# First attention of a two-layer block: key sums by a VectorE scan, probabilities turned by TensorE, the values' two parts in one stationary tile

## The edit

The scores are laid out as query by key. VectorE sums softplus over the keys in one scan per head, backwards, with a bf16 factor of 0 where a query block ends, and subtracts the sums from the scores; the split of softplus (ScalarE, GpSimd) and the suffix sums (TensorE) are gone. ScalarE takes the exponential, and ten TensorE transposes per head turn the probabilities to key by query. The high and the low part of a head's values stand side by side in one 128-column stationary tile, which makes two products instead of three; the sum of the two halves of the result is made when it is drained. `soft` and `stick` have two buffers. PSUM banks of some gate and convolution tiles, and the order of the steps on VectorE, ScalarE and GpSimd, differ too.

```diff
-        v_hi = put("v_hi", [P, TB, P], F32R)
-        v_lo = put("v_lo", [P, TB, P], F32R)
-        soft = put("soft", [P, 1280], F32)
-        sp = put("sp", [P, 1280], F32)
-        sp_hi = put("sp_hi", [P, 1280], F32R)
-        sp_lo = put("sp_lo", [P, 1280], F32R)
+        v_both = put("v_both", [P, TB, 2 * P], F32R)
+        soft = put("soft", [P, 2, 1280], F32)
+        stick = put("stick", [P, 2, 1280], F32)
+        keep = put("keep", [P, 1280], BF16)
+        av_rest = put("av_rest", [P, T], F32)
...
+        GATE_BANKS = {9: 7, 11: 2}
+        CONV_TILE_BANKS = (7, 0, 2, 3, 7, 0, 2, 3)
+        AT_BANKS = (1, 4, 5, 6, 2, 3, 1, 7)
...
# TensorE
-                for j in (0, 1, 3, 2):
-                    o = Z_COL[j]
-                    key = slice(j * P, (j + 1) * P)
-                    for t, (k, q) in enumerate(((k_hi, q_hi), (k_hi, q_lo), (k_lo, q_hi))):
+                for b in (3, 2, 0, 1):
+                    o = S_COL[b]
+                    tok, keys = slice(b * P, (b + 1) * P), slice(0, (b + 1) * P)
+                    for t, (q, k) in enumerate(((q_hi, k_hi), (q_hi, k_lo), (q_lo, k_hi))):
                         for h, r in zip(heads, rows):
-                            pe.matmul(z_of(h)[:, o:o + (TB - j) * P], k[r, key], q[r, j * P:T], start=j != 3 and t == 0, stop=False,
+                            pe.matmul(z_of(h)[:, o:o + (b + 1) * P], q[r, tok], k[r, keys], start=b != 0 and t == 0, stop=False,
                                       skip_group_check=True)
...
-            def suffix_sums(h):
+            def turn(h):
                 z = z_of(h)
-                pe.wait_ge(spl_ready, h + 1)
-                for parts in (sp_hi, sp_lo):
-                    for j in range(TB):
-                        w = slice(Z_COL[j], Z_COL[j] + (TB - j) * P)
-                        pe.matmul(z[:, w], tri[:, :], parts[:, w], start=False, stop=False, skip_group_check=True)
+                pe.wait_ge(prob_ready, h + 1)
                 for j in range(TB):
-                    for j2 in range(j + 1, TB):
-                        o = Z_COL[j] + (j2 - j) * P
-                        width = (TB - j2) * P
-                        for parts in (sp_hi, sp_lo):
-                            mm = pe.matmul(z[:, o:o + width], neg_ones[:, :], parts[:, Z_COL[j2]:Z_COL[j2] + width],
-                                           start=False, stop=False, skip_group_check=True)
-                mm.then_inc(r_ready, 1)
+                    for b in range(j, TB):
+                        o, src = Z_COL[j] + (b - j) * P, S_COL[b] + j * P
+                        mm = pe.transpose(z[:, o:o + P], stick[:, h % 2, src:src + P], ident[:, :])
+                mm.then_inc(turned, 1)
...
# weighted_values
-                    mm = products(ps[:, 7, j * P:T], v_hi[:, j, :], v_lo[:, j, :], pa_hi[:, w], pa_lo[:, w], first=j == 0)
+                    value = v_both[:, j, h % 2 * P:(h % 2 + 1) * P]
+                    pe.matmul(ps[:, 7, j * P:T], value, pa_hi[:, w], start=j == 0, stop=False, skip_group_check=True)
+                    mm = pe.matmul(ps[:, 7, j * P:T], value, pa_lo[:, w], start=False, stop=j == TB - 1, skip_group_check=True)
...
# gate(g)
-                if g > 12:
+                if g in (13, 15):
                     pe.wait_ge(m1_ready, 2 * (g - 12))
-                else:
-                    pe.wait_ge(tile_drained, CREDIT + T_G + (1 if g == 4 else g))
+                elif g == 9:
+                    pe.wait_ge(att_drained, 2)
+                elif g != 11:
+                    pe.wait_ge(tile_drained, CREDIT + T_G + {4: 1, 10: 9, 12: 11}.get(g, g))
...
# ScalarE
-            def soft_high(h):
-                act.wait_ge(sp_ready, h + 1)
-                if h:
-                    act.wait_ge(r_ready, h)
-                act.activation(sp_hi[:, :], sp[:, :], ACT.Copy).then_inc(sph_ready, 1)
             def probs(h):
-                act.wait_ge(r_ready, h + 1)
-                A.do(act.activation(z_of(h), z_of(h), ACT.Exp))
-                A.wait()
+                act.wait_ge(logp_ready, h + 1)
+                act.activation(stick[:, h % 2, :], stick[:, h % 2, :], ACT.Exp).then_inc(prob_ready, 1)
+
+            def prob_high(h):
+                act.wait_ge(turned, h + 1)
                 if h:
                     act.wait_ge(av_ready, h)
                 act.activation(pa_hi[:, :], z_of(h), ACT.Copy).then_inc(pah_ready, 1)
...
# VectorE
+            def key_sums(h):
+                if h == 0:
+                    dve.wait_ge(keep_ready, 1 + TB)
+                dve.wait_ge(sp_ready, h + 1)
+                x = stick[:, h % 2, :][:, ::-1]
+                V.do(dve.tensor_tensor_scan(x, keep[:, ::-1], x, 0.0, ALU.mult, ALU.add))
+
+            def log_probs(h):
+                x = stick[:, h % 2, :]
+                V.wait()
+                tt(x, z_of(h), x, ALU.subtract).then_inc(logp_ready, 1)
...
             def head_low(h):
-                rows = slice(64 * (h % 2), 64 * (h % 2) + 64)
+                rows, others = (slice(64 * k, 64 * k + 64) for k in (h % 2, 1 - h % 2))
                 dve.wait_ge(att_hi_done, h + 1)
-                low(b_lo[rows, CC + h // 2, :], ps[rows, 7, :], b_hi[rows, CC + h // 2, :]).then_inc(att_drained, 1)
+                V.do(low(av_rest[rows, :], ps[others, 7, :], b_hi[rows, CC + h // 2, :]))
+                V.wait()
+                tt(b_lo[rows, CC + h // 2, :], ps[rows, 7, :], av_rest[rows, :], ALU.add).then_inc(att_drained, 1)
...
# order on VectorE, head 1
             qk_low(1)
             softplus(1)
+            key_sums(1)
+            log_probs(1)
             gate_drain(5)
...
# order on VectorE, heads 2 to 7
                 softplus(h)
+                key_sums(h)
+                log_probs(h)
+                gate_drain(8 if h == 2 else 8 + h)
                 if h == 2:
+                    softplus(h + 1)
+                    key_sums(h + 1)
                     gate_drain(9)
+                    qk_low(2)
                 else:
-                    gate_drain(8 + h)
+                    softplus(h + 1)
                     conv_drain(2 * h - 8)
+                    key_sums(h + 1)
                     conv_drain(2 * h - 7)
-                softplus(h + 1)
+                    if h == 4:
+                        qk_low(3)
+                prob_low(h)
+                log_probs(h + 1)
```

More of the change, by code:

```diff
@@ L164, in two_layer_block @@
         sq_x = put("sq_x", [P, KC, T], F32)
-        tri_f = put("tri_f", [P, P], F32)
         r_exp0 = put("r_exp0", [P, TB, P], F32)
@@ L345, in two_layer_block @@
         P_COL = (0, 512, 1024, 896)
-        CONSTS = 14
+        CONSTS = 11
         OUT_BANK, PT_BANK, GATE_BANK = 0, 1, 7
@@ L565, in token_tiles @@
                     mm.then_inc(units_done, 1)
-            pe.wait_ge(consts, 6)
+            pe.wait_ge(consts, 5)
             pe.wait_ge(warm_set, 1)
@@ L605, in scores @@
                 pe.wait_ge(stage_lo, 2 * c + 2)
-                for j in (0, 1, 3, 2):
-                    o = Z_COL[j]
-                    key = slice(j * P, (j + 1) * P)
-                    for t, (k, q) in enumerate(((k_hi, q_hi), (k_hi, q_lo), (k_lo, q_hi))):
+                if heads[0] == 4:
+                    pe.wait_ge(tile_drained, CREDIT + T_G + 12)
+                if heads[0] == 6:
+                    pe.wait_ge(m1_ready, 4)
+                for b in (3, 2, 0, 1):
+                    o = S_COL[b]
+                    tok, keys = slice(b * P, (b + 1) * P), slice(0, (b + 1) * P)
+                    for t, (q, k) in enumerate(((q_hi, k_hi), (q_hi, k_lo), (q_lo, k_hi))):
@@ L610, in scores @@
                         for h, r in zip(heads, rows):
-                            pe.matmul(z_of(h)[:, o:o + (TB - j) * P], k[r, key], q[r, j * P:T], start=j != 3 and t == 0, stop=False,
+                            pe.matmul(z_of(h)[:, o:o + (b + 1) * P], q[r, tok], k[r, keys], start=b != 0 and t == 0, stop=False,
                                       skip_group_check=True)
                 for h in heads:
-                    for o in Z_COL:
+                    for b in range(TB):
+                        o = S_COL[b] + b * P
@@ L642, in weighted_values @@
                     pe.wait_ge(ln_var, 1)
-                if h >= 4:
+                if h == 2:
+                    pe.wait_ge(tile_drained, CREDIT + T_G + 10)
+                if h in (4, 6):
                     pe.wait_ge(m1_ready, 2 * (h - 4) + 1)
@@ L672, in conv_unit @@
                 pe.wait_ge(split_lo, KC + CC)
[L673 to L676, removed]
+                if i % 2 == 0:
+                    pe.wait_ge(att_drained, 4 + i)
+                half_tile(n, 0, CONV_TILE_BANKS[2 * i], c_hi, c_lo, 0).then_inc(conv_tiles, 1)
+                if i % 2 == 0:
+                    pe.wait_ge(tile_drained, CREDIT + T_G + 13 + i)
+                half_tile(n, 1, CONV_TILE_BANKS[2 * i + 1], c_hi, c_lo, 0).then_inc(units_done, 1)
             def conv_mean():
@@ L698, in _ @@
```

(146 more changed lines are left out.)

22 lines of the change are left out of this document (6 added, 16 removed).

## The program it belongs to

```python
def stick_breaking_attention(q, k, v):
    s_len = q.shape[1]
    scale = 1.0 / math.sqrt(q.shape[-1])
    outs = []
    for i in range(s_len // QBLOCK):            # QBLOCK = 128
        q0 = i * QBLOCK
        q1 = q0 + QBLOCK
        qb, kb, vb = q[:, q0:q1], k[:, :q1], v[:, :q1]
        z = jnp.einsum('bqhd,bkhd->bhqk', qb, kb) * scale
        mask = s_idx < t_idx
        log_1m = jnp.where(mask, jax.nn.log_sigmoid(-z), 0.0)
        rev_excl = lax.cumsum(log_1m, axis=3, reverse=True) - log_1m
        a = jnp.where(mask, jnp.exp(jax.nn.log_sigmoid(z) + rev_excl), 0.0)
        outs.append(jnp.einsum('bhqk,bkhd->bqhd', a, vb))
    return jnp.concatenate(outs, axis=1)
```

## Where the time went without the edit

| | before |
|---|---|
| device time, median of 3 runs | 1039.53 us (1039.51 to 1039.84) |
| span of the profiled execution | 1037.7 us |
| TensorE matmul busy | 1021.9 us (98%) |
| VectorE busy | 537.7 us (52%) |
| ScalarE busy | 463.7 us (45%) |
| GpSimd busy | 523.3 us (50%) |
| TensorE waits between 100 and 300 us | 2.5 us in all |
| granted TensorE clock | 9 tenths or more in every slice |

### Its profile

How to read it: one execution, slowest core, us unless ns; L and a number is a source line. 1 busy time by engine, 2 the same in 40 slices (tenths; PEclk the granted TensorE clock), 3 DMA queues, 4 the chain that set the end, 5 groups by cost and what they waited for, 6 DMA issues and landing times.

```text
span 1037.7 us, 13894 instructions
## 1 busy us (share of the span) xinstructions
PE 1021.9 (98%) x5163; PEld 853.4 (82%) x5163; DVE 537.7 (52%) x903; ACT 463.7 (45%) x690; POOL 523.3 (50%) x303
## 2 busy tenths in 40 slices
PE   9999999999999999999999999999999999999998
PEld 7888888788888987888888888889988778777787
DVE  6799785554362775434334311005824277675731
ACT  6222355888753453323333232223454347566540
POOL 4444565943535424444444446445286454665562
PEclk9999999999999999999999999999999999999999
DMA  7223231111142313222332233323122220111112
GB/s 252 83 99 102 82 97 51 56 62 62 61 183 83 121 44 100 101 94 88 101 101 101 83 114 103 106 102 125 60 81 82 81 74 29 61 63 41 41 61 81
DMA packets 26403, 91.12 MB, mean 88 GB/s; under 512 B 3056, under 2 KB 3184, under 8 KB 26224
## 3 DMA queue, kind: packets, MB, share of 16 engines
q1 hardware_dynamic: 26352, 90.42, 25.9%
HBM read 88.31 MB, written 2.10 MB: 87 GB/s over the span
## 4 chain that ended last, share of the span: by engine, by line
PE 82%; DVE 8%; issue 3%; POOL 3%; ACT 2%; DMA 1%; SPq 0%; DVEq 0%; POOLq 0%; ACTq 0%
PE ps L454 25%; PE ps L456 24%; PE ps L455 24%; POOL w_lo L2332 2%; DVE s L2173 1%; PE ps L914 1%; PE ps L938 1%; PE ps L631 1%; DVE resid L1983 1%; POOL sp_lo L2388 1%; PE ps L625 1%; PE ps L611 1%; DMA w_raw<-weights 1%; DVE a_lo L1666 1%; DVE sq_x L1659 1%
## 5 line engine op out<-in xcount | busy, mean ns | idle before, releaser
L2332 POOL TENSOR_TENSOR w_lo<-w_raw,w_hi 128x1024 fp32r<-128x1024 f32 x137 | 327.0, 2387 | 403.8 <-ACT w_hi L1115 351.0
L1115 ACT ACTIVATE w_hi<-w_raw 128x1024 fp32r<-128x1024 f32 x133 | 139.1, 1046 | 273.5 <-PE ps L456 273.5
L454 PE MATMUL ps<-a_hi,w_hi 128*128 128x512 f32 (+1 forms) x544 | 212.0, 390 | 3.5 <-DVE v_lo L1663 1.6
L456 PE MATMUL ps<-a_hi,w_lo 128*128 128x512 f32 (+1 forms) x544 | 207.0, 380 | 0.0
L455 PE MATMUL ps<-a_lo,w_hi 128*128 128x512 f32 (+1 forms) x544 | 206.8, 380 | 0.0
L454 PE MATMUL ps<-b_hi,w_hi 128*128 128x512 f32 x392 | 153.1, 390 | 0.8 <-POOL w_lo L2332 0.8
L456 PE MATMUL ps<-b_hi,w_lo 128*128 128x512 f32 x392 | 152.6, 389 | 0.0
L455 PE MATMUL ps<-b_lo,w_hi 128*128 128x512 f32 x392 | 152.5, 389 | 0.0
L454 PEld LDWEIGHTS ps<-a_hi,w_hi 128*128 128x128 f32 x544 | 102.3, 188 | 26.6 <-DVE v_lo L1663 2.9
L456 PEld LDWEIGHTS ps<-a_hi,w_lo 128*128 128x128 f32 x544 | 102.3, 188 | 20.2
L455 PEld LDWEIGHTS ps<-a_lo,w_hi 128*128 128x128 f32 x544 | 102.4, 188 | 18.7 <-issue 0.5
(11 more groups left out here) (347 smaller groups left out, 1804.1 us busy)
## 6 DMA issues: line engine op xcount, KB each, us to landing
w_raw<-weights SPq DMA_DIRECT2D x156, 512.0 KB, 3.3
resid<-x_t SPq DMA_DIRECT2D x8, 256.0 KB, 6.4
w_raw<-weights SPq DMA_DIRECT2D x8, 256.0 KB, 6.6
resid<-x_t SPq DMA_DIRECT2D x1, 2048.0 KB, 7.9
out_t<-out_sb SPq DMA_DIRECT2D x8, 256.0 KB, 2.0
vec<-vecs SPq DMA_DIRECT2D x1, 220.0 KB, 7.0
vec<-vecs SPq DMA_DIRECT2D x1, 4.0 KB, 1.8
```

Of the source, the lines that this page charges most:

```text
L454: pe.matmul(out, s_hi, m_hi, start=first, stop=False, skip_group_check=True)
L456: return pe.matmul(out, s_lo, m_hi, start=False, stop=last, skip_group_check=True)
L1115: act.activation(w_hi[:, k % 2, 0:width], w_raw[:, k, 0:width], ACT.Copy).then_inc(hi_ready, 1)
L2332: pool.tensor_tensor(w_lo[:, k % 2, 0:width], w_raw[:, k, 0:width], w_hi[:, k % 2, 0:width].bitcast(F32), ALU.subtract).then_inc(lo_ready, 1)
```

## Measured

The edit hardly moved the run time (+0.4%).

The changed kernel takes 1043.85 us (median of 5 runs, 1043.26 to 1044.16), the one before 1039.65 us beside it: a ratio of 1.004, 95% interval 1.0029 to 1.0051. It is 4.2 us slower, where 7.5 us faster was forecast.

What follows compares the result with a forecast made beforehand. The prediction took TensorE to bound the changed stretch: up to 18.7 us saved, 12 given back as new waits, a gain near 7.5 us. It forecast 1032 us, range 1023 to 1040.

Steps and rivals of the forecast that it cites:

- What the change saves: TensorE, first attention: 2.1 us a head, 17 us for eight heads, plus the GpSimd waits: up to 18.7 us.
- The scan's length: VectorE, each head: no row prices a scan; estimated at 2.7 us, as its feedback may cost twice as much.
- The wait before gate 6: Head 1: scan and subtraction stand ahead of gate tile 5's drain, so TensorE waits about 4 us for gate 6.
- what is given back: New TensorE waits behind VectorE's scans and subtractions return 12 of the 18.7 us saved, a gain near 7.5 us.
- heads 4 and 6: Next head's scan stands ahead of the convolution drain freeing bank 0 for gates 13 and 15: about 3 us each.
- Heads 2 and 3: TensorE waits some 2 us in these heads on the longer chain.
- The way to "slower": Scan of 4 us or more: waits grow by over 1.3 us each, VectorE limits, near 1044 us; slower given 0.11.

## Review

### Why the prediction was wrong

The forecast was 1032 us, 7.5 us faster; the kernel became 4.2 us slower.

**The main cause.** TensorE is the engine that bounds this kernel, and it now waits for VectorE. The key sums have moved from TensorE to a scan that takes VectorE 2.82 us a head, between a head's softplus and its probabilities, so that the drains and probabilities TensorE needs next come late. With the scan cut to 2 of 1280 columns, and nothing else changed, the kernel (which then leaves the sums out) took 1028.86 us, 15.0 us less than the changed kernel and 10.7 us less than the one before. So all other parts of the change together gain 10.7 us, and the scans cost 15.0. With full-length scans of a spare tile put beside the chain instead, where VectorE mostly waits, the kernel took 1035.80 us. The spare scans held VectorE longer than the real ones (31.8 against 22.6 us) and slowed GpSimd besides, so at most 6.9 of the 15.0 us come by the added load, and at least 8.1 us hang on the scan's place in the chain.

**What the change saves was right.** I took 2.72 us of suffix sums less 1.25 us of transposes and 0.65 us of values, 17 us for eight heads, and 1.7 us of waits for GpSimd. The trace after shows 1.03 us of transposes and 1.30 instead of 1.95 us of values: 8 x (1.69 + 0.65) = 18.7 us of work gone. The 2.5 us of old waits went too: 21.2 us against my 18.7, the difference mostly in the transposes.

**The scan's length was right.** I estimated 2.7 us; it took 2.82. The wait before gate 6 that I derived from it, 4 us, was 4.1. Both of its ends came some 1.1 us before where I put them, as what head 0 saves brings gate 5 forward (151.48 us, not 152.84), which I had left out: the drain started at 162.12 us and not at 163.2, and TensorE was done with head 0's values at 158.6 and not at 159.6.

**The step that failed is what is given back.** I gave back 12 us of new waits (less 18.7 that is 6.7 us and not 7.5, a slip). What came is 24.3 us: 16.9 us of waits, and some 7.4 us of matmuls at the lower clock, for which I had no term. Less the 21.2 us saved that is 3.1 of the 4.2 us; the rest lies in gaps too short for the list of waits. Part of the waits' sum was right by luck. For heads 4 and 6 I put 3 us each before gates 13 and 15; before gate 13 it was 1.3 us and before gate 15 nothing, but 4.0 us came in front of two convolution tiles, whose bank's drain stands behind the scans of heads 4 and 6: 5.3 us for 6. Heads 2 and 3, put at 2 us, waited 7.5: 3.4 before gate 9, 2.9 and 1.1 before their turns (the transposes of their probabilities). The 3.4 us I had not looked for, and they are not the scan's: they stayed at 3.4 us with the scan cut to 2 columns. Gate 9 was moved to the bank that head 1's result is drained from. ScalarE's part of that result had been put behind the first sigmoid of the convolution branch, and that sigmoid stood 7.6 us waiting for GpSimd. ScalarE's timeline of the changed kernel (start, length, instruction, idle before and whom it waited for):

```profile
187.31 0.63 ACT L1220 ACTIVATE q_raw<-q_raw 128x512 f32<-128x512 f32 x1 [7.58 <-POOL q_raw L2416]
...
189.29 0.59 ACT L1216 ACTIVATE b_hi<-ps 64x512 fp32r<-64x512 f32 x1
```

It costs the more as head 2's and 3's softplus stands behind it on ScalarE too. With this sigmoid moved behind the probabilities the waits of heads 2 and 3 went, but one of 6.4 us for a weight split on GpSimd came (GpSimd's four clamps ahead of it took 13.0 us beside VectorE's scans, 8.0 before the move), and the kernel took 1041.32 us, 2.5 us less than the changed one.

**A term was missing: the clock.** The sum priced every wait at its own length. In the traces the granted clock is 1.00 before and 0.94 after over 140 to 290 us, and behind four of the seven waits matmuls start 0.43 us apart, not 0.23, for some microseconds. The books then close: TensorE's busy time fell by 11.3 us, which is the 18.7 us of work gone less 7.4 us of slower matmuls, and its idle time grew by 15.4 us, which makes the span 4.1 us longer. The two costs do not simply add in an experiment, though. With repeated matmuls in five of the waits the clock stayed at 0.99, and the kernel took 1041.98 us, only 1.9 us less (and in three of eight runs hardly anything less), because a TensorE that comes earlier waits longer for the same chain. That run shows that the low clock comes with the waits. It doesn't show the clock as a cost of 7.4 us of its own: with five of the waits filled it gave back 1.9. The Trainium skill, "TensorE: Matmul & The Clock Gate", section "What's actually happening", says that the clock is throttled by default and that activity releases it; the trace agrees (0.43 us apart behind the 4.1 us wait, 0.23 before it).

**Order or load?** In head 1 it was order: with the drain of gate tile 5 moved ahead of the scan, the same work took 1040.35 us, 3.5 us less. In heads 4 to 7 it was the scan: cut to 2 columns, it left 0.6 of their 5.3 us of waits. Whether a better order could hide it there stays open. With the drains of gates 12 and 14 and the convolution drains moved as well, the waits only went from the drains to the turns and values (15.7 against 15.8 us in all) and the kernel took 1042.14 us. But in that order two of the scans met a weight split on GpSimd and took 4.8 us instead of 2.8, so it tells little of one in which they don't. There is little room in any case: VectorE was busy for 17.85 us of the 20 between 220 and 240 us; before it was 9.17. The changed kernel's busy time in this window, VectorE's the third number after the length:

```profile
220.00:240.00 20.00, 16.70 (x100) 13.65 (x99) 17.85 (x17) 16.62 (x18) 6.94 (x3) 1.00 0.15 54
```

VectorE's 55% of the whole span says nothing of this. The way to "slower" that I named was a scan of 4 us or more, with a kernel near 1044 us. 1043.85 us was measured, but with a scan of 2.82 us, so the kernel came there another way. Not tried, and open: gate 9 in another bank, and whether an order of all four engines exists that brings the changed kernel below the one before. The moves made here stop at 1040.35 us, which can't be told from 1039.57.

### What to carry to other kernels

Work taken off the bounding engine is worth its length only if what replaces it has slack at that place: add up the serial work of the receiving engine in that stage against the bounding engine's own work between the same two points, rather than reading its busy share over the span. For every instruction put into a fixed order, look at what stands behind it: a drain that frees a bank, or the output that another engine waits for. And in a sum, several waits of 3 to 4 us on a TensorE that hardly waited before should carry a term for its clock, with a bound that says part of it will hide in the next wait. Last, before an instruction with two SBUF inputs is moved on VectorE, look at what GpSimd does at that time: here two scans moved beside weight splits took 4.8 us instead of 2.8.

### What the runs showed of the hardware

A scan over 1280 float32 columns took 2.82 us, where a two-input subtraction or a softplus sum over as many took 1.48; over 2 columns it took 0.16 where nothing disturbed it. So a column cost (2.82 - 0.16) / 1278 = 2.1 ns.

VectorE and GpSimd held each other up when both worked on SBUF. The timeline of GpSimd after, the second weight split beside the scan at 202.34 us:

```profile
199.18 2.37 POOL L2357 TENSOR_TENSOR w_lo<-w_raw,w_hi 128x1024 fp32r<-128x1024 f32 x1 [5.98 <-ACT w_hi L1122]
202.65 4.71 POOL L2357 TENSOR_TENSOR w_lo<-w_raw,w_hi 128x1024 fp32r<-128x1024 f32 x1 [1.11 <-ACT w_hi L1122]
```

The same split took 2.37 us alone and 4.71 us there, and VectorE's next operation on two SBUF tiles (`q_lo`, at 205.66 us) took 2.25 us instead of 0.68. Where drains came ahead of the scans, two scans took 4.79 and 4.78 us beside a split. With the scan cut to 2 columns, three of these tiny scans still took 1.85, 1.35 and 1.35 us. With the sigmoid moved, four clamps on GpSimd took 13.0 us instead of 8.0 with two scans beside them. The softplus sum, with one input in PSUM, took 1.48 or 1.49 us all eight times in the changed kernel. The Trainium skill, "SBUF — State Buffer", section "SBUF: two separate sides", says that a VectorE operation with two SBUF inputs and a GpSimd operation that reads SBUF take a shared pair of ports in turn, each for its whole length; these durations agree with that. VectorE's steps of the old chain, softplus and the low part of the probabilities, each had one input in PSUM.
